# One stage for the head norms of a layer, and the gates of the mix computed as pairs of seven products

## The diff under test

It has four parts.

- The three stages behind each projection (`conv`, `head_norms`, `rope`) become one, `heads_stage`. All squares are formed first (three tiles by GpSimd, the others by ScalarE), all variances, all logarithms, all exponentials, each in its own row buffer, and the products go through two PSUM slots as 14 tasks in one order. Two barriers per layer go.
- The eight blocks `gates_a` leave the stage "select". There only the eight `gr` blocks stand ahead of GLA, and the GLA output is copied where it had been multiplied by the gate.
- The stage "mix" (16 plain blocks) goes. The tail begins with 12 pairs: four for the first gates, four for the second, four for the sparse attention's output product, each of 28 matmuls, with sums of data and weights by VectorE. The first matmul of a `w_out` block waits for the mixed tiles one by one.
- In the opening, the sums of squares of six tiles stand ahead of the first chunk of the modulation, two ahead of the second, and ScalarE forms all squares before it moves the first chunk's row.

```diff
-    counts += [("index", 6), ("gates_a", 8), ("gr", 8), ("gla", 16), ("gla_out", 8),
-               ("dsa", 16), ("mix", 16), ("out2", 8), ("up", 44), ("down", 24), ("ple", 8)]
+    counts += [("index", 6), ("gr", 8), ("gla", 16), ("gla_out", 8),
+               ("dsa", 16), ("mix", 24), ("out2", 8), ("up", 44), ("down", 24), ("ple", 8)]
...
     def pe_open(t):
+
+        def stat(k):
+            s = t.tiles % 2
+            t.tiles += 1
+            t.eng.wait_ge(squares[s].sem, t.next(squares[s]))
+            for c0, n in chunks(TC):
+                last = nc.tensor.matmul(ps(SLOT + c0, n), lhsT=con("ones", P), rhs=sb(TMP_AT + s * TC + c0, n),
+                                        start=k == 0, stop=k == KD - 1)
+            last.then_inc(squares_used[s].sem, 1)
         t.eng.wait_ge(act_to_pe.sem, t.next(act_to_pe))
         for c in range(MODCHUNKS):
+            for k in (range(6), range(6, KD), (), ())[c]:
+                stat(k)
             t.eng.wait_ge(mod_in[c].sem, t.next(mod_in[c]))
             if c >= 3:
                 t.eng.wait_ge(mod_moved.sem, t.next(mod_moved))
@@ -478,14 +487,6 @@
                 last = nc.tensor.matmul(ps(c % 3 * 512, 512, 0, 2), lhsT=con("vec", 2, off=2 * k),
                                         rhs=sb(MODW_AT + c * MODW + k * 512, 512), start=k == 0, stop=k == KD - 1)
             last.then_inc(mod_done.sem, 1)
-            for k in range(2 * c, 2 * c + 2):
-                s = t.tiles % 2
-                t.tiles += 1
-                t.eng.wait_ge(squares[s].sem, t.next(squares[s]))
-                for c0, n in chunks(TC):
-                    last = nc.tensor.matmul(ps(SLOT + c0, n), lhsT=con("ones", P), rhs=sb(TMP_AT + s * TC + c0, n),
-                                            start=k == 0, stop=k == KD - 1)
-                last.then_inc(squares_used[s].sem, 1)
         t.eng.wait_ge(mod_moved.sem, t.next(mod_moved, 3))
...
@@ -507,13 +508,12 @@
         def move(c):
             t.eng.wait_ge(mod_done.sem, t.next(mod_done))
             nc.scalar.activation(sb(MODROW_AT + c * 512, 512, 0, 2), ps(c % 3 * 512, 512, 0, 2), ACT.Copy).then_inc(mod_moved.sem, 1)
-        for c in range(MODCHUNKS):
-            square(2 * c)
-            square(2 * c + 1)
-            if c < MODCHUNKS - 1:
-                move(c)
+        for k in range(KD):
+            square(k)
+        move(0)
         act_root(t, TC)
-        move(MODCHUNKS - 1)
+        for c in range(1, MODCHUNKS):
+            move(c)
...
+    def head_groups(l):
+
+        w = layer_shapes(l)
+        return [(GK_AT, 1, "halves", GD, "gkn", TC)] + [(GQ_AT + j * TC, 1, "halves", GD, "gqn", w) for j in range(3)] + \
+               [(CKV_AT, 1, "ones", P, "kvn", TC), (CQ_AT, 2, "ones", 2 * P, "qn", w)]
+
+    HEAD_ROWS = [KM_AT, KM_AT + TC, KM_AT + 2 * TC, KM_AT + 3 * TC, U_AT, U_AT + TC, HW_AT]
+    ROPED = [GK_AT, GQ_AT, GQ_AT + TC, GQ_AT + 2 * TC]
+    MEAN, VAR, TURN_K, PW0, PW1 = 0, 7, 8, 11, 13
+    TURNS = [8, 9, 10, 12]
+
+    def head_slot(i):
+        return i % 2 * SLOT
+
+    def pe_heads_stage(t, l):
         cols = chunks(layer_shapes(l))
+        base = 14 * l
+
+        def task(i, width, operands):
+            if base + i >= 2:
+                t.eng.wait_ge(head_read.sem, base + i - 1)
+            for c0, n in chunks(width):
+                for k, (lhsT, at) in enumerate(operands):
+                    last = nc.tensor.matmul(ps(head_slot(i) + c0, n), lhsT=lhsT, rhs=sb(at + c0, n), start=k == 0, stop=k == len(operands) - 1)
+            last.then_inc(head_done.sem, 1)
+
+        def turn(i):
+            t.eng.wait_ge(head_normed.sem, 7 * l + i + 1)
+            task(TURNS[i], T, [(con("turn_gqa", P), ROPED[i])])
+
+        def v_bank(n):
+            if n >= 2:
+                t.eng.wait_ge(v_moved[n % 2].sem, t.next(v_moved[n % 2]))
+            return BANK6 + 512 * (n % 2)
+
+        def values(j0, j1):
+            t.eng.wait_ge(head_normed.sem, 7 * l + 5)
+            for j in range(j0, j1):
+                nc.tensor.matmul(ps(v_bank(3 + j), MH * MV), lhsT=sb(CKV_AT + j * P, P), rhs=par("uv", MH * MV),
+                                 start=True, stop=True).then_inc(v_done[(3 + j) % 2].sem, 1)
+
+        def mix(m, i):
+            t.eng.wait_ge(conv_silu.sem, 2 * l + 2)
+            task(i, layer_shapes(l), [(par("pw", P, off=k * CC + m * P), ACC_AT + k * TC) for k in range(2)])
+
+        task(MEAN, layer_shapes(l), [(con("ones", P), ACC_AT + j * TC) for j in range(2)])
+        squared = 0
+        for g, (_, tiles, ones, _, _, w) in enumerate(head_groups(l)):
+            if g < 4:
+                t.eng.wait_ge(head_squared.sem, 6 * l + g + 1)
+            else:
+                t.eng.wait_ge(pool_squared.sem, 3 * l + g - 3 + tiles - 1)
+            task(1 + g, w, [(con(ones, P), HEAD_ROWS[squared + k]) for k in range(tiles)])
+            squared += tiles
+        for b, j0 in enumerate(range(0, 10, 4)):
+            at = v_bank(b)
+            for j in range(j0, min(j0 + 4, 10)):
+                last = nc.tensor.transpose(ps(at + (j - j0) * P, P), sb(GV_AT + j * P, P), con("ident", P))
+            last.then_inc(v_done[b % 2].sem, 1)
+        t.eng.wait_ge(head_squared.sem, 6 * l + 6)
+        task(VAR, layer_shapes(l), [(con("ones", P), TMP_AT + j * TC) for j in range(2)])
+        turn(0)
+        turn(1)
+        turn(2)
+        values(0, 4)
+        mix(0, PW0)
+        turn(3)
+        values(4, 10)
+        mix(1, PW1)
+        for n in (11, 12):
+            t.eng.wait_ge(v_moved[n % 2].sem, t.next(v_moved[n % 2]))
+        t.eng.wait_ge(head_read.sem, base + 14)
+
+    def act_heads_stage(t, l):
+        width = layer_shapes(l)
+        groups = head_groups(l)
+
+        def move(n, out, w):
+            t.eng.wait_ge(v_done[n % 2].sem, t.next(v_done[n % 2]))
+            nc.scalar.activation(sb(out, w), ps(BANK6 + 512 * (n % 2), w), ACT.Copy).then_inc(v_moved[n % 2].sem, 1)
+        for g in range(4):
+            w = groups[g][-1]
+            nc.scalar.activation(sb(HEAD_ROWS[g], w), sb(groups[g][0], w), ACT.Square).then_inc(head_squared.sem, 1)
+        t.eng.wait_ge(conv_centred.sem, l + 1)
         for j in range(2):
+            nc.scalar.activation(sb(TMP_AT + j * TC, width), sb(ACC_AT + j * TC, width), ACT.Square).then_inc(head_squared.sem, 1)
+        rows = [(HEAD_ROWS[g], groups[g][-1]) for g in range(6)] + [(STAT_AT, width)]
+        for g, (at, w) in enumerate(rows):
+            if g == 6:
+                for b, j0 in enumerate(range(0, 10, 4)):
+                    move(b, VG_AT + j0 * P, min(4, 10 - j0) * P)
+            t.eng.wait_ge(head_var.sem, 7 * l + g + 1)
+            nc.scalar.activation(sb(at, w), sb(at, w), ACT.Ln).then_inc(act_step.sem, 1)
+        t.eng.wait_ge(act_step.sem, t.next(act_step, 7))
+        for g in (0, 1, 6, 2, 3, 4, 5):
+            at, w = rows[g]
+            nc.scalar.activation(sb(at, w), sb(at, w), ACT.Exp, scale=-0.5).then_inc(head_root.sem, 1)
+        for j in range(2):
+            t.eng.wait_ge(conv_scaled.sem, 2 * l + j + 1)
+            nc.scalar.activation(sb(ACC_AT + j * TC, width), sb(ACC_AT + j * TC, width), ACT.Silu,
+                                 bias=par("lnb", off=j), scale=par("lnw", off=j)).then_inc(conv_silu.sem, 1)
+        t.eng.wait_ge(head_normed.sem, 7 * l + 4)
+        t.eng.wait_ge(k_turned.sem, l + 1)
+        for b in range(4):
+            nc.scalar.activation(sb(KM_AT + b * TC, TC, 64, 96), sb(KR_AT, TC, 0, 32), ACT.Copy)
+        for j in range(10):
+            move(3 + j, VM_AT + j * MH * MV, MH * MV)
+
+    def pool_heads_stage(t, l):
+
+        t.eng.wait_ge(heads_start.sem, l + 1)
+        for i, at in enumerate((CKV_AT, CQ_AT, CQ_AT + TC)):
+            w = TC if i == 0 else layer_shapes(l)
+            nc.gpsimd.tensor_tensor(sb(HEAD_ROWS[4 + i], w), sb(at, w), sb(at, w), ALU.mult).then_inc(pool_squared.sem, 1)
+
+    def dve_heads_stage(t, l):
         width = layer_shapes(l)
...
+        def step(ins, ev=dve_step):
+            ins.then_inc(ev.sem, 1)
+            t.eng.wait_ge(ev.sem, t.next(ev))
+
+        def done(i):
+            t.eng.wait_ge(head_done.sem, base + i + 1)
+
+        def variance(i, at, n, w):
+            done(i)
+            step(nc.vector.tensor_scalar(sb(at, w), ps(head_slot(i), w), 1.0 / n, EPS, ALU.mult, ALU.add), head_var)
+            t.eng.drain().then_inc(head_read.sem, 1)
+            t.next(head_read)
+
+        def normed(g):
+            at, tiles, _, _, gain, w = groups[g]
+            for j in range(tiles):
+                step(nc.vector.scalar_tensor_tensor(sb(at + j * TC, w), sb(at + j * TC, w), par(gain, off=j if tiles > 1 else 0),
+                                                    sb(HEAD_ROWS[g], w), ALU.mult, ALU.mult), head_normed)
+
+        def roots(n):
+            t.eng.wait_ge(head_root.sem, 7 * l + n)
+
+        def rope(i):
+            table = TAB_AT + TAB["gqa_cos"]
+            at = ROPED[i]
```

(170 more changed lines are left out.)

228 lines of the change are left out of this document (60 added, 168 removed).

## What the kernel has to compute

```python
def rms_norm(x, g):
    xf = x.astype(jnp.float32)
    y = xf * lax.rsqrt(jnp.mean(xf * xf, axis=-1, keepdims=True) + EPS)
    return (y * g.astype(jnp.float32)).astype(x.dtype)
...
def hybrid_layer(...):                       # twice, depth 2
    h = rms_norm(x, norm_w) * (1.0 + scale[:, None, :]) + shift[:, None, :]
    hc = rms_norm(ctx, norm_w) * (1.0 + scale_c) + shift_c
    p = h @ w_in
...
    k_mla, v_mla = mla_keys_values(p_kv, mla_kv_norm, mla_w_ukv, row, col)   # rms_norm, two products, RoPE
    q_mla = mla_query(p, mla_q_norm, mla_w_uq, row, col)
    o_mla = block_attention(...)
    k_gqa, v_gqa = gqa_keys_values(p_kv, gqa_k_norm, row, col)              # rms_norm per head, RoPE
    q_gqa = gqa_query(p, gqa_q_norm, row, col)
    o_gqa = block_attention(...)
    o_conv = conformer_conv(...)             # taps, then silu(layer_norm(y)) @ pw_w + pw_b
    y = concatenate([o_mla, o_gqa, o_conv], axis=-1) * jax.nn.silu(p[..., OFF_GATE:])
    x_new = x + gate[:, None, :] * (y @ w_out)
...
def second_block(x, ...):
        proj = x @ w_in[i]
        gq, gk, gv, gr, ga, dq, ckv, iq, ik, iw, gates = jnp.split(proj, _split_points(), axis=-1)
...
        o_a = gla_chunked(q_a, k_a, v_a, log_a)
        o_a = rms_norm_2(o_a, ...) * jax.nn.silu(gr)
        y_a = o_a @ w_gla_proj[i]
...
        o_b = dsa_attention(q_b, c_kv, iq_b, ik, iw_b)     # the 256 keys of the highest index scores
        y_b = o_b @ w_dsa_proj[i]                          # (after the product by w_uv)

        gate_a, gate_b = jnp.split(gates, 2, axis=-1)
        mixed = (jax.nn.sigmoid(gate_a) * y_a + jax.nn.sigmoid(gate_b) * y_b) @ w_out[i]
        x = layer_norm_2(DEEPNORM_ALPHA * x + mixed, ln1_g[i], ln1_b[i])
...
        ffn = (jax.nn.silu(h_gate) * h_val) @ w_down[i]     # h: x @ w_up, then three taps
...
```

## Baseline

| what | value |
|---|---|
| median of 3 runs | 5003.1 us (5001.62 to 5003.62) |
| the profiled execution's own time | 4999.76 us |
| its span | 4998.0 us |
| TensorE (PE) busy | 4650.9 us, 93% of the span |
| VectorE (DVE) busy | 2182.8 us, 44% |
| ScalarE (ACT) busy | 1312.8 us, 26% |
| GpSimd (POOL) busy | 38.1 us, 1% |
| mean granted TensorE clock | 0.971 of full speed |

### Profiler output for the unedited kernel

How to read it: one execution, slowest core, us unless ns; L and a number is a source line. 1 busy time by engine, 2 the same in 40 slices (tenths; PEclk the granted TensorE clock), 3 DMA queues, 4 the chain that set the end, 5 groups by cost and what they waited for, 6 DMA issues and landing times. The chain is left out here.

```text
span 4998.0 us, 47375 instructions
## 1 busy us (share of the span) xinstructions
PE 4650.9 (93%) x19278; PEld 2508.4 (50%) x19278; DVE 2182.8 (44%) x3676; ACT 1312.8 (26%) x2000; POOL 38.1 (1%) x74
## 2 busy tenths in 40 slices
PE   7998799899898799898999999999999999999996
PEld 2554466664443467753445764555544444444442
DVE  4344555540115555521596230333310355555554
ACT  2002544430201544411301340333310121110023
POOL 1000000000000000000000000000000000000000
PEclk9999899999999899999999999999999999999998
DMA  5300000012010000010011001000001211111111
GB/s 215 112 30 21 1 1 1 1 38 92 21 38 30 1 1 1 1 61 31 21 38 38 30 17 39 17 18 13 18 30 46 72 55 42 42 42 42 67 47 63
DMA packets 46111, 186.87 MB, mean 37 GB/s; under 512 B 5024, under 2 KB 5024, under 8 KB 44128
## 3 DMA queue, kind: packets, MB, share of 16 engines
q1 hardware_dynamic: 35136, 131.09, 7.7%
q0 software_dynamic: 10784, 53.09, 2.9%
HBM read 174.72 MB, written 9.44 MB: 37 GB/s over the span
## 5 line engine op out<-in xcount | busy, mean ns | idle before, releaser
L412 PE MATMUL psum<-arena 128*128 128x512 f32 x3040 | 1203.5, 558 | 39.1 <-ACTq L396 23.0
L412 PEld LDWEIGHTS psum<-arena 128*128 128x128 f32 x3040 | 575.4, 189 | 665.2 <-issue 651.3
L1918 PE MATMUL psum<-arena 128*128 128x512 f32 x1736 | 746.5, 591 | 1.2 <-DVE arena L2208 1.2
L1918 PEld LDWEIGHTS psum<-arena 128*128 128x128 f32 x1736 | 327.6, 189 | 419.8 <-issue 416.4
L951 PE MATMUL psum<-arena 64*128 64x512 f32 (+3 forms) x1200 | 407.5, 538 | 18.0 <-ACT arena L906 14.1
L1037 DVE TENSOR_REDUCE arena<-psum 128x1 f32<-128x1280 f32 (+1 forms) x216 | 294.3, 1366 | 65.5 <-PE psum L951 65.5
L960 PE MATMUL psum<-arena 128*128 128x128 f32 x1968 | 292.9, 278 | 21.1 <-ACT arena L1013 19.8
L960 PEld LDWEIGHTS psum<-arena 128*128 128x128 f32 x1968 | 226.2, 141 | 170.1 <-issue 113.2
L1008 ACT ACTIVATE arena<-psum,arena 128x1280 f32<-128x1280 f32 (+1 forms) x216 | 266.2, 1233 | 140.6 <-DVE arena L1037 136.5
L1891 PE MATMUL psum<-arena 128*128 128x512 f32 x640 | 285.2, 606 | 17.5 <-ACT arena L2025 14.4
L2208 DVE TENSOR_TENSOR arena<-arena,psum 128x512 f32<-128x512 f32 x224 | 154.1, 688 | 301.2 <-PE psum L1918 295.5
(11 more groups left out here) (262 smaller groups left out, 4278.8 us busy)
## 6 DMA issues: line engine op xcount, KB each, us to landing
arena<-stream SPq DMA_DIRECT2D x240, 512.0 KB, 3.5
arena<-mod_t POOLq DMA_DIRECT2D x32, 512.0 KB, 4.6
arena<-mod_w POOLq DMA_DIRECT2D x4, 2048.0 KB, 25.6
arena<-x SPq DMA_DIRECT2D x4, 1280.0 KB, 16.3
arena<-x POOLq DMA_DIRECT2D x8, 640.0 KB, 5.4
x_mid<-arena POOLq DMA_DIRECT2D x8, 640.0 KB, 3.4
arena<-x_mid POOLq DMA_DIRECT2D x8, 512.0 KB, 4.3
out<-arena POOLq DMA_DIRECT2D x2, 2048.0 KB, 7.5
```

Of the source, the lines that this page charges most:

```text
L412: last = nc.tensor.matmul(ps(slot * SLOT + c0, n), lhsT=sb(w + k * P, P), rhs=rhs(k, c0, n), start=k == 0, stop=k == nk - 1)
L1918: last = nc.tensor.matmul(ps(pair_bank(j, p), HALF), lhsT=lhsT(k), rhs=rhs(k), start=k == 0, stop=k == nk - 1)
```

## Timing with the edit

The kernel needs nearly the same time, 0.48% less.

The changed kernel takes 4976.95 us (median of 5 runs, 4975.65 to 4982.06) against 5002.21 us (5 runs, 5001.09 to 5003.62): the ratio is 0.9952, 95% interval 0.9937 to 0.9966. It is 25 us faster. Forecast were 4954 us and a range of 4932 to 4978 us, so the time lies just inside the range, but the gain, 25 us, is about half of the forecast one of 48 us. The profiled execution of the changed kernel took 4980.05 us, its span is 4978.3 us, 19.7 us under that of the kernel before.

What follows compares the result with a forecast made beforehand. TensorE's order was taken to set the end in all four places; heads -80, opening -19, select -18 and tail +69 us sum to -48 us, giving 4954 us, range 4932 to 4978 us.

Steps and rivals of the forecast that it cites:

- The opening: Before the first projection: sums of squares fill TensorE's 16.8 us wait for modulation weights; projection starts near 64 us: -19 us.
- The selection: Stage "select": 110 us of TensorE's work go, but VectorE's selection does not shorten and TensorE waits: only -18 us.
- a clock that the forecast named as a risk: Select stage: a few us of the gain may be lost to a lower clock after TensorE's wait.
- The tail: Kernel's end: 12 pairs take 289 us against 220 us for 16 blocks; barrier -3 us, exposed sums and gates +3 us: +69 us.
- The heads stage: Projection to attention: VectorE's work becomes the chain, convolution's mean and variance exposed ahead; 69 and 62 us: -80 us.
- The way to a slower time: Select returns nothing, modulation weights hold the opening, heads give only 50 us: +19 us, 5022 us; slower by over 0.2%: 0.03.

## Review

### Why the forecast had the direction and three of its terms, and missed the size

**The main cause of the outcome.** The kernel got 25 us faster, and that is a sum of two gains and one loss. It gave 19.8 us in the opening and 49.1 us in the two heads stages (stage starts of the two profiles), and lost 48.6 us by the way in which the gates are computed: +66.8 us where they stand now, -18.2 us where the first ones stood. The loss is the eight blocks of the first gates, which were moved out of the selection stage into the tail. With only these put back beside the selection, the kernel took 4896.4 us, 80.5 us under the changed kernel. Beside the selection they cost TensorE 108 us of work and the kernel 18 us of time, because TensorE otherwise waits there while VectorE does 275 us of work in either case; in the tail their four pairs cost 96 us. The second gates and the output product, also formed as pairs there, took 193.8 us in place of 223.2 us. Seven products in place of eight save 12.5% of such work, and pay only where TensorE is what ends the stage. This loss was in the forecast; what halved the forecast gain of 48 us is the heads stage, -49 us in place of -80 us.

**The opening, forecast -19 us: right (-19.8 us).** The sums of squares start at 10.7 us, in the wait for the modulation weights, and the projection starts at 64.2 us, not 83.5 us. The forecast had said near 64 us. The trace showed both numbers that were needed, the idle start and the norm's chain behind it.

**The selection, forecast -18 us for 110 us of TensorE's work taken away: right (-18.2 us).** The forecast chain was ScalarE's copies of the values, held behind VectorE's decays, and then GLA's second keys, 27.5 us, half of which need the second copy. TensorE waited 89.1 us ahead of these keys. With ScalarE's two copies made before it waits for VectorE, the kernel took 4960.1 us (16.9 us less), and 69.0 us of wait remained, for VectorE's selection and the decays behind it. So about 20 us of the wait were PSUM held by ScalarE, and 69 us VectorE's. That the forecast was met to 0.2 us is partly luck: VectorE's third product came 5.6 us earlier in the stage (318.0 against 323.6 us behind its start), where 4 us were forecast, and the keys took 30.1 us and not 27.6 us, at a clock that the forecast named as a risk but put at nothing in the sum. The first keys' block ended at 2656.6 us, behind the second copy (2654.7 us), so that at the end it was TensorE itself and not the copy that the second block waited for.

**The tail, forecast +69 us: right (+66.8 us up to the `w_out` product).** The 336 matmuls took 289.2 us, 0.861 us each, with TensorE never waiting 1 us for VectorE, which now had 134 us of work beside them.

**The heads stage, forecast -80 us: this step failed (-49.1 us).** The forecast said that in one stage VectorE's work becomes the chain, with only the convolution's mean and variance exposed ahead of it, and estimated 69 and 62 us for the two layers. They took 85.1 and 74.8 us. One stage in place of three is shorter (159.9 us for the two layers, 208.9 us before), but VectorE's work was not the chain throughout: in layer 0 it was busy for 56.1 us, 6.4 us more than before, and waited 27.5 us. The estimate had no term for operations that get slower, and none for waits behind the order of TensorE's tasks.

- GpSimd squares three tiles at the moment when VectorE turns MLA's key ahead of the convolution's mean. VectorE's three operations took 3.34, 3.23 and 3.15 us, where each took 1.2 us in the kernel before, so that the mean came 5.6 us late. With the squares on ScalarE they took 1.2 us again and the stages 81.4 and 71.1 us.
- TensorE runs its tasks in order. Transposes whose PSUM ScalarE empties only behind a logarithm stood ahead of the variance (8.3 us of VectorE idle there), and values' products ahead of the two pointwise products (5.2 and 5.0 us). With the order changed the kernel took 4955.0 us, 22.0 us less, and the stages 73.9 and 65.1 us.

With both edits the stages took 70.2 and 61.3 us, near the forecast's 69 and 62. That is 28.4 us of the 31 us that the forecast missed (159.9 us for the two stages, 131.5 us with both edits); 2 us of the rest are that the forecast took 112 and 99 us for the stages before, where the starts give 110.8 and 98.1 us. The kernel's own time with both was 4954.1 us, no better than with the changed order alone within the spread of these runs. In the profile the 7.5 us that the squares on ScalarE add in the stages are lost again in unchanged stretches, 6.8 us of them in one where the clock stood at 0.50 for 30.8 us and not for 17.1 us. Whether that belongs to the kernel or to the run is open.

**The way to a slower time** was put as three failures at once: the heads give only 50 us because their 14 tasks wait for each other at two PSUM slots, the opening gives nothing, the selection nothing. The heads' number came true (49 us), but not for that reason: the order changed, with the same two slots, gave back 20.9 us of the stages. The other two failures did not come, and 5022 us was far off.

### What to carry to other kernels

Before matrix work is moved to a place where it is cheaper, ask what ends the stage that it leaves: work that TensorE does while it would otherwise wait for another engine costs only what it adds to the stage (18 us here), not its length (110 us), and 12.5% off a full price of 110 us cannot make up for that. When stages are merged, lay out each in-order queue and look for small tasks that wait for a third engine ahead of tasks on the chain; here moving four lines was worth 22 us. Give an idle engine work only after a look at what runs on the others at that moment: in the stage where GpSimd was given three squares, ScalarE sat idle for 9.9 us.

### What the runs showed of the hardware that was not expected

**VectorE and GpSimd hold each other up.** Three squares of GpSimd (each over 1280 columns) and three operations of VectorE with both inputs in SBUF filled 428.9 to 438.8 us together. VectorE's operations grew from 1.2 us to 3.15 to 3.34 us, though they touch 32 partitions only. GpSimd was held as well: its first square took 2.3 us in layer 0, where it began first, and 3.4 us, in the same shape, in layer 1, where VectorE began 0.02 us ahead. There VectorE's first operation was not slowed, the next two were. The timelines of GpSimd and of VectorE there, in the changed kernel:

```profile
1540.39 9.04 POOL L819 TENSOR_TENSOR arena<-arena 128x1280 f32<-128x1280 f32 x3 [351.05 <-DVE arena L2597]
```

```profile
1540.37 1.21 DVE L866 TENSOR_TENSOR arena<-arena 32x1024 f32<-32x1024 f32 x1
1541.62 3.23 DVE L867 TENSOR_TENSOR arena<-arena 32x1024 f32<-32x1024 f32 x1
1544.95 2.73 DVE L869 TENSOR_TENSOR arena<-arena 32x1024 f32<-32x1024 f32 x1
```

The Trainium skill, "SBUF — State Buffer", section "SBUF: two separate sides", says that the port pair which the two engines share is "an exclusive lock, not a bandwidth split", and names VectorE's operations with two SBUF inputs against a GpSimd operation that reads SBUF. This trace agrees: an operation of 1.2 us that begins behind GpSimd's grows by up to 2.1 us, and the one that began first kept its length.

**The clock after the wait.** In the last 40 us of the wait of 89 us and in the first 4 us of the keys TensorE was granted 0.50 of its clock, 1.2 of 2.4 GHz, and the full clock from 2646 us on. The windows of the changed kernel:

```profile
2600.00:2640.00 40.00, 0.00 (x0) 0.00 (x0) 33.00 (x45) 6.53 (x6) 0.00 (x0) 0.50 0.00 0
2640.00:2642.00 2.00, 1.73 (x2) 0.84 (x3) 1.97 (x6) 1.41 (x2) 0.00 (x0) 0.50 0.04 8
2642.00:2644.00 2.00, 2.00 (x4) 0.86 (x3) 1.53 (x8) 0.40 (x3) 0.00 (x0) 0.50 0.00 0
2644.00:2646.00 2.00, 2.00 (x5) 0.87 (x4) 0.00 (x0) 2.00 (x8) 0.00 (x0) 0.74 0.00 0
2646.00:2670.00 24.00, 24.00 (x57) 10.52 (x56) 4.59 (x4) 7.08 (x19) 0.00 (x0) 1.00 0.07 22
```

The keys' 30.1 us are 2.4 us over their time in the kernel before. The idle wait of 89 us cost TensorE that much behind it, which is small beside the wait.

**The same work at different clocks.** GLA's eight output blocks, the same 256 matmul records, took 110.8 us before, 112.7 us in the changed kernel and 114.3 us with both edits of the heads stage. In all three TensorE waits 5.1 us for VectorE in the middle of them, and the clock then stands at 0.50, but for 6.8, 10.2 and 13.7 us (before, changed kernel, both edits):

```profile
2992.60:2999.40 6.80, 3.65 (x16) 3.27 (x16) 3.82 (x11) 0.28 (x2) 0.00 (x0) 0.50 0.00 0
```

```profile
2911.30:2921.50 10.20, 6.49 (x20) 4.57 (x21) 4.75 (x10) 0.00 (x0) 0.00 (x0) 0.50 0.00 0
```

```profile
2884.20:2897.90 13.70, 9.88 (x24) 5.89 (x25) 4.84 (x11) 0.00 (x0) 0.00 (x0) 0.50 0.00 0
```

At half the clock, 3.4 and 6.9 us more of it should cost 1.7 and 3.5 us (an estimate from these rows); 1.9 and 3.5 us were measured. Whole runs show the same: with both edits, three runs at a mean granted clock of 0.971 took 4954.1 to 4956.2 us and the fourth, at 0.973, took 4946.7 us. Why the same wait is followed by longer and shorter stretches is not shown.
